# One encoder layer on eight cores: key and value weights and the experts' constants loaded during the x tiles, ring one chunk on, two raw weight places, scratch 4 KB, fewer fillers

**Profiler page.** One profiled execution on the slowest core, in us unless ns is written; L12 is line 12 of the kernel. 1 busy time (PEld: TensorE's weight loads), 2 busy tenths in 40 slices (PEclk: granted clock), 3 DMA queues, 4 the chain that ended last, 5 costly groups with the idle time before them and its releaser, 6 DMA issues. The chain is left out here.

```text
span 935.2 us, 10183 instructions; the slowest of 8 cores (922.3 to 935.2 us)
## 1 busy us (share of the span) xinstructions
PE 781.7 (84%) x3118; PEld 512.9 (55%) x3118; DVE 563.3 (60%) x997; ACT 280.8 (30%) x488; POOL 199.6 (21%) x182
## 2 busy tenths in 40 slices
PE   8999999999999989999783649676768768656777
PEld 6677888888888747657572315232423324222335
DVE  5468577666666535767837556455556565575544
ACT  7153322212121145767611202131211212322323
POOL 0314320200200000000003233333333333343230
PEclk8999999999999989999987779889997988899799
DMA  8820210211100949999988999999999999999991
GB/s 232 265 55 23 91 46 23 68 46 46 46 1 1 302 149 282 318 289 334 331 293 253 300 317 321 324 337 330 335 323 337 335 337 334 337 316 322 330 327 50
DMA packets 31414, 212.93 MB, mean 228 GB/s; under 512 B 4496, under 2 KB 6128, under 8 KB 11520
## 3 DMA queue, kind: packets, MB, share of 16 engines
q0 software_dynamic: 19808, 138.04, 44.7%
q1 hardware_dynamic: 11408, 74.23, 24.8%
q10 hardware_dynamic: 144, 0.00, 0.0%
HBM read 211.69 MB, written 0.57 MB: 227 GB/s over the span
## 5 line engine op out<-in xcount | busy, mean ns | idle before, releaser
L1769 PE MATMUL peer_expert_acc<-peer_rows,peer_diagonal 128*128 128x512 f32 x508 | 266.9, 685 | 126.0 <-ACT peer_diagonal L1843 126.0
L1769 PEld LDWEIGHTS peer_expert_acc<-peer_rows,peer_diagonal 128*128 128x128 f32 x508 | 108.9, 220 | 276.7 <-issue 276.7
L1701 POOL DMA_INDIRECT peer_rows<-in_peer_uv,peer_expert x128 | 148.0, 1157 | 514.3 <-DVE peer_expert L1914 254.2
L1966 DVE SCALAR_TENSOR_TENSOR peer_rows<-peer_rows,peer_h 128x1024 f32<-128x1024 f32 x128 | 155.0, 1227 | 119.9 <-DMA peer_rows<-in_peer_uv,peer_expert 117.7
L374 PE MATMUL banks<-split_input,prefix_w_hi 128*128 128x512 f32 x320 | 90.4, 403 | 3.2 <-ACT split_input L616 1.7
L374 PE MATMUL prefix_odd_banks<-split_input,prefix_w_hi 128*128 128x512 f32 x320 | 90.3, 404 | 0.0
L767 DVE SCALAR_TENSOR_TENSOR prefix_conv<-prefix_padded,prefix_taps,prefix_conv 128x1024 f32<-128x1024 f32 x60 | 81.7, 1362 | 6.3
L1838 ACT ACTIVATE peer_hidden<-peer_hidden 128x4 f32<-128x4 f32 (+1 forms) x38 | 7.9, 207 | 234.2 <-DVE peer_rows L1966 234.1
L374 PEld LDWEIGHTS banks<-split_input,prefix_w_hi 128*128 128x128 f32 x320 | 59.8, 191 | 18.6 <-issue 5.1
L374 PEld LDWEIGHTS prefix_odd_banks<-split_input,prefix_w_hi 128*128 128x128 f32 x320 | 60.2, 190 | 15.7 <-issue 2.0
L374 PE MATMUL prefix_odd_banks<-split_input,prefix_w_lo 128*128 128x512 f32 x160 | 50.8, 398 | 0.0
(11 more groups left out here) (353 smaller groups left out, 1065.7 us busy)
## 6 DMA issues: line engine op xcount, KB each, us to landing
stream<-in_w_stream SPq DMA_DIRECT2D x24, 2048.0 KB, 13.7
prefix_w_raw<-in_w_xbc SPq DMA_DIRECT2D x20, 512.0 KB, 3.4
prefix_staging<-in_x_t SPq DMA_DIRECT2D x8, 512.0 KB, 6.7
prefix_staging<-in_w_xbc SPq DMA_DIRECT2D x4, 512.0 KB, 14.8
prefix_staging<-scratch_own_sum POOLq DMA_DIRECT2D x4, 512.0 KB, 4.4
apart<-in_w_stream SPq DMA_DIRECT2D x1, 2048.0 KB, 19.1
peer_rows<-in_peer_uv,peer_expert POOLq DMA_INDIRECT x128, 11.2
halo_h<-in_x_t SPq DMA_DIRECT2D x1, 1024.0 KB, 10.7
```

Source lines behind the costliest of these rows:

```text
L1701: pool.indirect_dma_start(rows[:, r, :], None, a["peer_uv"], bass.IndirectOffsetOnAxis(ap=expert[:, slot:slot + 1], axis=0)).then_inc(gath ...
L1769: mm = pe.matmul(expert_acc[:, half, :], diagonal[:, slot % DIAGONALS, :], rows[:, slot % RING, D + half * HALF:D + (half + 1) * HALF], st ...
L1966: dve.scalar_tensor_tensor(out=u, in0=u, scalar=1.0, in1=h[:], op0=ALU.mult, op1=ALU.mult, accum_out=hidden[:, slot:slot + 1]).then_inc(do ...
```

**Timings so far.**

| | us |
|---|---|
| time before, median of 3 (lowest, highest) | 940.86 (931.77, 965.05) |
| profiled execution: own time | 936.77 |
| profiled execution: span of the slowest core | 935.2 |
| spans of the 8 cores | 922.3 to 935.2 |
| granted TensorE clock of the 8 cores | 0.922 to 0.932 |

**Task.**

```python
h = rms_norm(x, norm_mix_g[i])
proj = h @ w_in[i]
q, k, v, z, xbc, dt_raw, g_att, g_ssm = jnp.split(proj, offsets, axis=-1)
o_att = window_attention(q, k, v, ...) @ w_o_attn[i]
o_ssm = ssd_mixer(z, xbc, dt_raw, ...) @ w_o_ssm[i]
mixed = jax.nn.sigmoid(g_att) * o_att + jax.nn.sigmoid(g_ssm) * o_ssm
x = x + (mixed @ w_out[i]).astype(x.dtype)
x = x + peer(rms_norm(x, norm_ffn_g[i]), w_peer_q[i], peer_sub_keys[i], peer_u[i], peer_v[i])
ple_gate = jax.nn.sigmoid(rms_norm(x, norm_ple_g[i]) @ w_ple_gate[i])
x = x + ((p[i] @ w_ple[i]) * ple_gate).astype(x.dtype)
...
def peer(h, w_q, sub_keys, u_tab, v_tab):
    ...
    def block(args):
        hb, ib, gb = args
        u = jnp.take(u_tab, ib, axis=0)
        act = jnp.einsum('thkd,td->thk', u, hb).astype(jnp.float32)
        act = (jax.nn.gelu(act) * gb).astype(hb.dtype)
        v = jnp.take(v_tab, ib, axis=0)
        return jnp.einsum('thk,thkd->td', act, v).astype(hb.dtype)
```

**Modification.** Chunk 0 (keys and values) gets a place of its own behind the tiles of the prefix phase that are dead by then, and is loaded between two x tiles; the experts' constants (`ExpertInputs.load`, 16 key tables and small rows) are loaded two tiles later, no longer behind chunk 11. The ring's turns start at chunk 1, so four chunks, 1 to 4, are loaded at the end of the prefix phase, and chunk 5 is the first that waits for a place. The raw weights have two places for three, with the loads' order at the start moved to fit. The scratch for descriptors goes from 8192 to 4096, `KEEP_WARM` from 12 to 5, and the gate chunk is issued behind chunk 13 for 12.

```diff
             self.rounded = split_input[:].rearrange("p s (r k) (t n) -> p (s r) (k t) n", r=self.PLACES // 2, n=HALF)
         self.places = ctx.enter_context(nc.sbuf_tensor("stream", [P, self.PLACES, KD, HALF], F32))[:]
         self.arrived = [ctx.enter_context(nc.semaphore(f"stream_arrived{r}")) for r in range(self.PLACES)]
-        self.apart_arrived = ctx.enter_context(nc.semaphore("stream_apart_arrived"))
+        self.apart_arrived, self.early_arrived = (ctx.enter_context(nc.semaphore("stream_" + what)) for what in ("apart_arrived", "early_arrived"))
+
+    def turn_of(self, c):
+
+        return (QUERY_CHUNK if c == GATE_CHUNK + 1 else c) - 1
 
     def ring_place(self, c):
 
-        if c == GATE_CHUNK + 1:
-            c = QUERY_CHUNK
-        return (c + self.PLACES // 2) % self.PLACES
+        return (self.turn_of(c) + self.PLACES // 2) % self.PLACES
 
     def place(self, c):
 
+        if c == 0:
+            return self.early
         return self.apart if c == GATE_CHUNK else self.places[:, self.ring_place(c), :, :]
 
     def rest(self, c):
...
 
     def landing(self, c):
 
+        if c == 0:
+            return self.early_arrived, 16
         if c == GATE_CHUNK:
             return self.apart_arrived, 16
-        if c == GATE_CHUNK + 1:
-            return self.arrived[QUERY_CHUNK % self.PLACES], 16 * (QUERY_CHUNK // self.PLACES + 2)
-        return self.arrived[c % self.PLACES], 16 * (c // self.PLACES + 1)
+        turns = self.turn_of(c) // self.PLACES + (2 if c == GATE_CHUNK + 1 else 1)
+        return self.arrived[self.turn_of(c) % self.PLACES], 16 * turns
 
     def load(self, engine, weights, c):
 
...
 HALO_COLS = 2 * P
 
 
-def prefix_phase(nc, a, const, stream, banks, halo_h, rstd_col, y_own, bias, rel_row_dram, own_sum_dram):
+def prefix_phase(nc, a, const, stream, banks, experts, halo_h, rstd_col, y_own, bias, rel_row_dram, own_sum_dram):
 
 
 
...
         staging = sb("staging", [P, DEPTH, T])
         decay = staging[:, 0:2, :].rearrange("p b (h t) -> p b h t", h=HEADS_PER_GROUP)
         x_scaled = staging[:, 2:4, :].rearrange("p b (c k) -> p b c k", c=BLOCKS)
-        RAW = 3
+        RAW = 2
         w_raw, w_hi, w_lo = sb("w_raw", [P, RAW, D]), sb("w_hi", [P, 2, D], F32R), sb("w_lo", [P, 2, D], F32R)
-        wdt_raw, wdt_parts = sb("wdt_raw", [P, KD, SSM_HEADS]), sb("wdt_parts", [P, KD, 2 * SSM_HEADS], F32R)
-        wdt_hi, wdt_lo = wdt_parts[:, :, 0:SSM_HEADS], wdt_parts[:, :, SSM_HEADS:]
-
-        square = sb("square", [P, 2, T])
-        diagonal = square[:, 0, :].rearrange("p (c t) -> p c t", t=P)
-        dt_rows = square[0:2 * SSM_HEADS, 1, :]
         gain = sb("gain", [P, KD])
         taps = sb("taps", [P, len(TILES), TAPS + 1])
         mean, aux = sb("mean", [P, BLOCKS]), sb("aux", [P, BLOCKS])
...
 
         padded = sb("padded", [P, T + TAPS - 1])
         square_sum = padded[:, 0:T]
-        padded_c = square[:, 0, 0:GROUPS * C_COLS].rearrange("p (g t) -> p g t", t=C_COLS)
-        own_sum_rows = square[0:SSM_HEADS, 0, GROUPS * C_COLS:GROUPS * C_COLS + P]
         conv = sb("conv", [P, 3, T])
 
         b_nat = sb("b_nat", [P, OWN, GROUPS, P])
...
         valid = sb("valid", [P, BLOCKS])
         dt_bias, rate, d_skip = (sb(what, [P, SSM_HEADS]) for what in ("dt_bias", "rate", "d_skip"))
         dt = sb("dt", [P, BLOCKS, SSM_HEADS])
-        work = [sb(f"work{k}", [P, BLOCKS, SSM_HEADS]) for k in range(4)]
         step = sb("step", [P, BLOCKS, SSM_HEADS])
         after = sb("after", [P, OWN, SSM_HEADS])
         weight = sb("weight", [P, BLOCKS, SSM_HEADS])
         grown, own_sum = sb("grown", [P, SSM_HEADS]), sb("own_sum", [P, SSM_HEADS])
+
+        with nc.sbuf_tensor("early_chunk", [P, KD, HALF], F32) as early_chunk:
+            stream.early = early_chunk[:]
+        square = sb("square", [P, 2, T])
+        diagonal = square[:, 0, :].rearrange("p (c t) -> p c t", t=P)
+        dt_rows = square[0:2 * SSM_HEADS, 1, :]
+        padded_c = square[:, 0, 0:GROUPS * C_COLS].rearrange("p (g t) -> p g t", t=C_COLS)
+        own_sum_rows = square[0:SSM_HEADS, 0, GROUPS * C_COLS:GROUPS * C_COLS + P]
+        work = [sb(f"work{k}", [P, BLOCKS, SSM_HEADS]) for k in range(4)]
+        wdt_raw, wdt_parts = sb("wdt_raw", [P, KD, SSM_HEADS]), sb("wdt_parts", [P, KD, 2 * SSM_HEADS], F32R)
+        wdt_hi, wdt_lo = wdt_parts[:, :, 0:SSM_HEADS], wdt_parts[:, :, SSM_HEADS:]
+        sb("behind_early", [P, KD * HALF - 2 * T - 4 * BLOCKS * SSM_HEADS - 3 * KD * SSM_HEADS])
 
         odd_banks = ps("odd_banks", [P, 2, HALF])
         turn = ps("turn", [P, 2, HALF])
...
                     load(k)
                 if k == DEPTH:
                     sp.dma_start(flat(wdt_raw[:]), a["w_dt"]).then_inc(wdt_in, 16)
+            sp.wait_ge(low, 1)
             load(2)
             sp.dma_start(halo_h[:], a["x_t"].rearrange("(k p) t -> p k t", p=P)[:, :, T - HALO_COLS:]).then_inc(halo_in, 16)
-            for n in range(RAW, RAW + 2):
+            for n in range(RAW + 1, RAW + 3):
                 sp.wait_ge(low, n - RAW + 1)
                 load(n)
 
...
                 sp.wait_ge(squared, KD - DEPTH + g + 1)
                 at = (WIDE + g) * P
                 sp.dma_start(staging[:, g, :], a["w_xbc"][at:at + P, :]).then_inc(c_in[g], 16)
-            for n in range(RAW + 2, WIDE):
+            for n in range(RAW + 3, WIDE):
                 sp.wait_ge(low, n - RAW + 1)
                 load(n)
+                if n == X_AT + 5:
+                    sp.wait_ge(own_sum_stored, 16)
+                    sp.wait_ge(x_ready, 1)
+                    stream.load(sp, a["w_stream"], 0)
+                if n == X_AT + 7:
+                    experts.load(sp, a)
 
             sp.wait_ge(rest_used, 1)
-            for c in range(stream.PLACES):
-                if c == stream.PLACES // 2:
+            for c in range(1, stream.PLACES + 1):
+                if c == stream.PLACES // 2 + 1:
                     sp.wait_ge(product, WIDE)
                 stream.load(sp, a["w_stream"], c)
 
...
            ("oa", (15,)), ("oa", (16,)), ("out", (17,)), ("out", (18,))]
 MADE_BEFORE = 2
 BY_ACT = 12
-KEEP_WARM = 12
-EXPERTS_BEHIND, GATE_BEHIND = 11, 12
+KEEP_WARM = 5
+GATE_BEHIND = 13
 
 
 HIGH_PLACE = {2: "y", 3: "score", 5: "score", 6: "y"} | {c: c % 2 for c in range(CHUNKS.index("os"), len(CHUNKS))}
...
             sp.dma_start(sink[:], a["attn_sinks"].partition_broadcast(P)).then_inc(small_in, 16)
             for dst, what in ((qk_gain, "qk_norm_g"), (y_gain, "ssm_norm_g")):
                 sp.dma_start(dst[:], a[what]).then_inc(small_in, 16)
-            for c in range(stream.PLACES, GATE_CHUNK):
-                if c > stream.PLACES:
-
-                    wait_used(sp, c - stream.PLACES)
+            for c in range(stream.PLACES + 1, GATE_CHUNK):
+                wait_used(sp, c - stream.PLACES)
                 if c == QUERY_CHUNK:
 
                     sp.wait_ge(product, made(BY_ACT - 1))
                     sp.dma_start(x_own[:], a["x_own"]).then_inc(x_own_in, 16)
                     experts.load_embedding(sp, a)
                 stream.load(sp, a["w_stream"], c)
-                if c == EXPERTS_BEHIND:
-                    experts.load(sp, a)
                 if c == GATE_BEHIND:
 
                     sp.wait_ge(scaled, KV_HEADS)
...
         bias = sb("bias", [P, Q_HEADS, KEYS_SEEN])
         sb("behind_bias", [P, KD * HALF - Q_HEADS * KEYS_SEEN])
         banks = ctx.enter_context(nc.psum_tensor("banks", [P, 2, HALF], F32))
-        prefix_phase(nc, a, const, stream, banks, halo_h, rstd_col, y, bias, rel_row, own_sum)
-        experts, x_t = ExpertInputs(nc, ctx, halo_h), sb("x_t", [P, KD, P])
+        experts = ExpertInputs(nc, ctx, halo_h)
+        prefix_phase(nc, a, const, stream, banks, experts, halo_h, rstd_col, y, bias, rel_row, own_sum)
+        x_t = sb("x_t", [P, KD, P])
         mix_phase(nc, a, const, stream, banks, experts, halo_h, rstd_col, y, bias, x1, x2, x_t)
         peer_phase(nc, a, const, stream, banks, experts, x1, x_t, x2, out, stored)
 
...
 
 
 def build_program(shapes):
-    nc = bass.Bass("TRN2", target_bir_lowering=False, dynamic_dma_scratch_size=8192)
+    nc = bass.Bass("TRN2", target_bir_lowering=False, dynamic_dma_scratch_size=4096)
     arrays = {k: nc.dram_tensor("in_" + k, shape, mybir.dt.from_np(dtype), kind="ExternalInput").ap()
               for k, (shape, dtype) in shapes.items()}
     out = nc.dram_tensor("out", (P, D), F32, kind="ExternalOutput").ap()
```

**Forecast.** Bounds: TensorE in the x tiles, the weight stream at the mix stage's end, gathered rows in the experts. Terms 3 + 3.3 = 6.3 us off 940.86 gave 934; likeliest 933 us, as one profiled execution took 936.77; range 923 to 944.

**Outcome.** Run time stayed within half a per cent, down by 0.42%.

| | before | after |
|---|---|---|
| median time, us, 23 runs each, side by side | 929.37 | 925.49 |
| ratio, 95% interval | | 0.9958, 0.9943 to 0.9974 |
| span of core 1 in the profiled execution, us | 935.2 | 922.5 |

The account below looks back on a forecast made before the run.

Parts of the forecast that it names:

- the fewer filler matmuls: Both phase ends: fillers lie on the path, so seven of twelve fewer give 1.66 us each time, 3.3 us in all.
- the 1.2 us that it gave for the wait behind the fillers: Both phase ends: the next phase's first matmul starts 1.2 us after the fillers.
- the term for the experts' constants: Mix stage, full DMA: about 1.7 MB leaves, worth 5.5 us, part becoming idle DMA; counted 3 us, between 0 and 5.5.
- the key and value chunk brings nothing: Mix stage's start: taking the 2 MB chunk out of the stream buys little, since the next chunk waits for a place.
- the ring one chunk on: Mix stage's start: starting the ring one chunk later only widens the DMA hole, share 0.30 from 348 to 354 us.
- two raw places and the early loads cost nothing: X tiles: both fall where the DMA is mostly idle and should cost nothing.
- the gain is passed on whole to the gathers: Experts stage: the summed 6.3 us reaches the gathers undiminished.
- The way to the other side: Experts' gathers: half the descriptor scratch keeps fewer in flight, costing 50 us, giving 983 us; slower by over 2%: 0.08.
- the start: Whole kernel: the time before the change was taken as 940.86 us, from which the gain was subtracted.

**Why the direction was right and one term of the sum was not.**

**The main cause of the gain is the fewer filler matmuls.** The changed kernel takes 0.9958 of the time before (0.9943 to 0.9974), some 3.9 us less; with the twelve fillers put back and all else of the change kept, the ratio is 0.9996 (0.9982 to 1.001). TensorE was the last engine at the barrier at both phase ends (on core 1 VectorE's last work ended at 333.6 us for 337.9 at the first and at 481.5 for 483.4 at the second), so each of the seven fillers lay on the path: ten records took 1.28 us where 24 took 2.84, and the next phase's first matmul came 1.56 us earlier after them, twice, 3.1 us in all. The prediction had put 3.3 us on this, and that step held, but for the 1.2 us that it gave for the wait behind the fillers at both ends: at the first end it is 3.6 us, with twelve and with five. With the fillers cut to five in the kernel before and nothing else changed the ratio was 0.9973 (0.9949 to 0.9998), in agreement, though too wide to prove by itself that they are the whole.

**Off by its size was the term for the experts' constants.** The prediction counted 3 us for taking about 1.7 MB out of a stretch whose DMA was full, 5.5 us of transfer less a part that would turn into idle DMA. All of it did, as far as the times can tell. With the constants loaded late again in the changed kernel, the ratio was 0.9944 (0.9925 to 0.9963), no worse than with them early. The DMA share from 400 to 420 us was 0.70 with the constants away and 0.93 with them back, and TensorE was busy for all of the 20 us in both. A DMA share of 1.00 was read as a bound there; but the load queue waited 112.9 us for TensorE to free places, and 113.2 us after the change. The transfers filled the time that TensorE left them. Where the stream does bind is later: from 440 to 470 us the DMA share is 1.00 in both kernels, and TensorE is busy for 24.0 us of the 30 before and 26.6 after. The waits of ScalarE for the stream on core 1 before, 14.6 us, began at 426.6 us, while the constants were issued at 392.5 us; chunks 12 and 13 in between were held by their places until 402 and 412 us. These waits were 8.5 us on core 1 after the change, but that is not its doing: with the constants late again they were 8.5 us too, and their median over the cores, 12.5 us in this execution of before, was 6.6 in the old kernel with half the scratch and 8.0 in the changed one (without cores 4 and 5).

The length of the mix phase says the same, from ScalarE's first instruction in it to its first in the peer phase, median of the cores (for the changed kernel without cores 4 and 5, whose granted clock was 0.90), worked out from the timelines:

| kernel | fillers at its end | mix phase, us |
|---|---|---|
| before | 12 | 141.0 |
| before, half scratch | 12 | 139.8 |
| changed, twelve fillers | 12 | 138.3 |
| before, five fillers | 5 | 135.5 |
| before, none at the first end and five at the second | 5 | 136.8 |
| changed | 5 | 137.4 |
| changed, constants late | 5 | 137.5 |
| changed, keys and values late | 5 | 136.4 |

With five fillers the old loads give 135.5 and 136.8 us and the changed ones 136.4 to 137.5: nothing is gained. With twelve the changed loads stand 1.5 us under the lower one of before, but the two of before differ by 1.2 us between themselves, and from twelve fillers to five the old loads differ by 3.0 to 5.5 us where the fillers account for 1.6; so these medians hold more than the fillers and the loads, and are no finer than a few us. The times are: the interval of the changed kernel with twelve fillers (0.9982 to 1.001) leaves at most 1.7 us, 0.0018 of 930, for all of the change but the fillers. A gain of about 1 us from the loads is not excluded, one of 3 us is.

**That the key and value chunk brings nothing held.** The prediction said that the ring one chunk on would only widen the hole at the start of the mix phase. The DMA share from 337 to 349 us fell from 0.57 to 0.02, chunk 5 still waited for TensorE, and with the key and value chunk loaded at its old time the changed kernel measured 0.9954 (0.9941 to 0.9967).

**That two raw places and the early loads cost nothing held.** The fillers at the end of the prefix phase began at 334.6 us on the median core before and at 334.5 after. In other executions it was 334.1 and 333.6 us with the old loads, 333.7 and 334.5 with the constants early, and 332.9 in the one with only the constants late; a cost of up to a microsecond in the x tiles is not excluded.

**That the gain is passed on whole to the gathers held as far as can be read.** The two phase ends give 3.1 us, the time 3.9 us with an interval of 1.5 us either way.

**The way to the other side did not come.** The prediction gave 983 us if half the scratch for descriptors held back the gathers, by 50 us for an eighth less rate over 400 us (which would be 57 us). Half the scratch alone measured 0.9999 (0.9977 to 1.002), with 11.1 us to landing for 11.2.

**The level was off by the start.** The predicted 933 us stands 7.5 us over the measured 925.49; 940.86 us, a median of three, was too high a start by 11.5 us, and the sum was too large by about 2.4 us (6.3 for 3.9). The step from 940.86 less 6.3, which is 934.6 and not 934, to 933 was a choice between this start and the 936.77 us of one execution. That 925.49 us lies in a range of 923 to 944 us is no support for the terms: the range is several times as wide as the gain.

Not tried: the ring one chunk on alone, the place of the gate chunk alone, and three raw places with the rest of the change.

**What to carry to other kernels.**

A full DMA is not yet the bound: look at what the issuing queue waits for, and at whether the engines stand in that very stretch. Here TensorE was busy for all of the stretch from which 1.7 MB were taken, the next chunks were issued when it freed their places, and the bytes became idle DMA; in the stretch where it did stand, behind a full DMA, nothing was taken out. And price keep-warm matmuls like any other work at a phase end: they cost their full length wherever TensorE is the last to arrive at a barrier, and are worth keeping, in the smallest number, only where the next matmuls show a clock that falls without them. At the second end here VectorE's last work ended 0.3 us before the fifth filler did (474.6 for 474.9 us), and a filler takes 0.26 us; so by an estimate from these rows, going below four would save nothing more there. That was not run.

**What the runs showed of the hardware.**

The same fillers were worth something at one barrier and nothing at the other. At the end of the prefix phase TensorE stood 3.6 us idle before the first matmul of the mix phase, and that phase began at a reduced clock on most cores, with twelve fillers as with five or none. The first 2.5 us on core 1, with twelve, and then in the changed kernel with five:

```profile
341.50:344.00 2.50, 2.46 (x3) 1.18 (x4) 0.93 (x1) 2.50 (x4) 0.00 (x0) 0.50 0.92 226
```

```profile
339.50:342.00 2.50, 2.44 (x3) 1.18 (x4) 0.92 (x1) 2.50 (x4) 0.00 (x0) 0.50 0.00 0
```

It is not so on every core. Over the first 8 us of the phase the median core had 0.79 with twelve, with five and with none at this end, the rest of the kernel as before; single cores had 0.61 to 1.00 over all the runs, and some began the phase at the full clock and kept it: one of eight in the changed kernel with twelve fillers, three with five and the keys and values late, one with none at this end and five at the other. So the number of fillers does not decide it here.

At the end of the mix phase, with 1.21 us of idle time behind the fillers, the queries ran at full clock with twelve and with five (3.81 us for 32 matmuls), and with none, after 0.68 us and then 2.02 us idle around four short transposes, they began at half clock (5.19 to 6.71 us on seven of eight cores). The Trainium skill, "TensorE: Matmul & The Clock Gate", section "Part 1: The HAM clock gate", has two clocks, 1.2 and 2.4 GHz, of which the lower is the default that activity releases. The trace agrees on the two levels: on core 1 the granted clock of these stretches was 0.50 behind the longer idle times and 1.00 behind the shorter one.
